# Idle TensorE products placed behind mid-chain semaphores in five norms, one head norm and two routers

## The edit

Every norm behind the memory norm (five of them have transposes) gets a wait for `ms_ready` and four more idle products, between the idle products that were there and the wait for the scaled blocks. Layer 0's head norm gets a wait for `oms_ready` and three idle products. The router runs eight idle products instead of three between the count of places and the gather, in both layers.

```diff
@@ norm_T
                 if n in (N_XA0, N_XA1):
                     late_quarter(n != N_XA0, 0)
                     keep_clock(4)
                 elif n > N_MEM:
                     keep_clock(14)
+                if n > N_MEM:
+                    pe.wait_ge(ms_ready, n + 1)
+                    keep_clock(4)
                 pe.wait_ge(xs_act, n + 1)
                 pe.wait_ge(xs_dve, n + 1)
@@ mixer0
                 ins.then_inc(o_done, 1)
                 fill(3)
+                pe.wait_ge(oms_ready, 1)
+                keep_clock(3)
 
                 pe.wait_ge(on_ready, 1)
@@ moe
                 ins.then_inc(rank_done, 1)
 
-                keep_clock(3)
+                keep_clock(8)
                 pe.wait_ge(hi_split, TB * (L + 1))
```

## The program it belongs to

```python
def rms_norm(x, g):
    y = x * rsqrt(mean(x * x, axis=-1) + EPS)
    return y * g

for i in range(2):
    h = rms_norm(x, norm_mix_g[i])
    x = x + (hgrn_conv_mixer(h, ...) if i == 0 else diff_attention(h, ...))
    x = x + memory_cross_attention(rms_norm(x, norm_xattn_g[i]), mem_n, ...)
    x = x + hierarchical_moe(rms_norm(x, norm_ffn_g[i]), ...)   # router, then 16 experts
return rms_norm(x, final_norm_g)
# in hgrn_conv_mixer: o = rms_norm(o, hg_norm) per head, ahead of the output projection
```

## The kernel as it stood

| what | value |
|---|---|
| median of three runs | 1044.42 us |
| profiled execution: its own time / its span | 1045.56 / 1043.7 us |
| TensorE busy (matmul) | 976.3 us, 94% |
| TensorE share of the chain that ended last | 78% |
| expert weights on that chain (DMA) | 6% |
| granted TensorE clock over the whole run | 0.98 |
| granted clock, 528 to 530 us / 530 to 532 us / 534 to 536 us | 1.00 / 0.58 / 1.00 |
| granted clock, 296.2 to 299.1 us / 299.1 to 305 us / 307 to 309 us | 0.85 / 0.50 / 1.00 |
| granted clock, 791 to 793.7 us / 793.7 to 795 us / 797 to 799 us | 0.90 / 0.50 / 1.00 |
| granted clock, 181 to 183 us / 183 to 185 us | 0.79 / 0.50 |
| share of DMA busy, 284 to 299.1 us / 303 to 309 us | near 1.00 / 0.00 |
| TensorE waits for DMA in layer 1's experts (800 us to the end) | none listed |

### One profiled run, no edit

The page is one execution under the profiler, slowest core; times in us unless marked ns, Lnnn a source line. Parts: engine busy times, 40 slices in busy tenths (PEclk is TensorE's granted clock), DMA queues, the critical chain, the costliest instruction groups (busy, mean ns, idle before and its releaser), DMA issues.

```text
span 1043.7 us, 16114 instructions
## 1 busy us (share of the span) xinstructions
PE 976.3 (94%) x6408; PEld 709.9 (68%) x6420; DVE 352.0 (34%) x725; ACT 341.8 (33%) x598; POOL 306.9 (29%) x293
## 2 busy tenths in 40 slices
PE   5999998999989999988889999999998999999995
PEld 4987897898765555545479878789875555455452
DVE  3251454213272333322330035421327233233234
ACT  5654323445521111101164534444552111111112
POOL 3874752752500000000058800175240000000000
PEclk9999999999979999999999999999998999999999
DMA  9994442232457999999996734233255899999951
GB/s 347 394 289 159 165 161 81 100 143 81 185 218 323 426 423 424 425 426 424 409 378 217 263 111 153 81 118 125 81 205 219 365 427 425 424 422 427 419 241 41
DMA packets 54678, 280.47 MB, mean 269 GB/s; under 512 B 2472, under 2 KB 3504, under 8 KB 38064
## 3 DMA queue, kind: packets, MB, share of 16 engines
q1 hardware_dynamic: 53088, 276.55, 67.2%
q10 hardware_dynamic: 1488, 2.48, 0.7%
HBM read 275.62 MB, written 1.06 MB: 265 GB/s over the span
## 4 chain that ended last, share of the span: by engine, by line
PE 78%; DMA 8%; DVE 6%; ACT 4%; issue 2%; SPq 1%; POOL 1%; DVEq 0%; ACTq 0%; POOLq 0%
PE ps L1481 23%; PE ps L1765 21%; PE ps L1794 10%; DMA ring<-in_moe_w 6%; PE ps L1497 5%; PE ps L1499 3%; PE ps L1803 2%; PE ps L1710 1%; PE ps L1551 1%; PE ps L1695 1%; PE ps L1453 1%; PE ps L1749 1%; PE ps L1533 1%; PE ps L1776 1%; SPq L524 1%
## 5 line engine op out<-in xcount | busy, mean ns | idle before, releaser
L658 POOL TENSOR_TENSOR arena_r<-ring,arena_r 128x512 fp32r<-128x512 f32 x112 | 145.4, 1307 | 182.9 <-ACT arena_r L708 176.7
L1765 PE MATMUL ps<-ring,arena 128*64 128x256 f32 x1536 | 176.4, 384 | 5.3 <-DMA ring<-in_moe_w 5.3
L1765 PEld LDWEIGHTS ps<-ring,arena 128*64 128x64 f32 x1536 | 109.9, 138 | 71.6 <-issue 21.3
L621 POOL COPY arena<-arena 128x256 f32 x64 | 23.9, 400 | 408.3 <-PE ps L1765 303.0
L658 POOL TENSOR_TENSOR vmem_r<-ring,kmem_r 128x512 fp32r<-128x512 f32 x80 | 106.4, 1344 | 77.2 <-ACT kmem_r L708 72.9
L1794 PE MATMUL ps<-ring,xs 128*64 128x512 f32 x384 | 87.7, 598 | 4.8 <-DMA ring<-in_moe_w 3.1
L708 ACT ACTIVATE arena_r<-ring 128x512 fp32r<-128x512 f32 x112 | 68.8, 633 | 65.8 <-PE ps L1481 65.8
L1349 DVE SCALAR_TENSOR_TENSOR hT_r<-ps,st,hT_r 64x512 fp32r<-64x512 f32 x64 | 48.0, 750 | 124.8 <-ACT hT_r L927 123.7
L934 ACT ACTIVATE xs<-ps 128x256 f32<-128x256 f32 x32 | 12.3, 383 | 222.4 <-PE ps L1765 222.3
L1481 PE MATMUL ps<-arena_r,hT_r 128*128 128x512 f32 x256 | 70.7, 396 | 2.2 <-issue 2.2
L708 ACT ACTIVATE kmem_r<-ring 128x512 fp32r<-128x512 f32 x80 | 49.3, 629 | 57.2 <-PE ps L1481 56.9
(11 more groups left out here) (304 smaller groups left out, 1536.1 us busy)
## 6 DMA issues: line engine op xcount, KB each, us to landing
ring<-in_moe_w SPq DMA_DIRECT2D x66, 2048.0 KB, 19.4
spare<-in_moe_w SPq DMA_DIRECT2D x10, 2048.0 KB, 17.5
arena<-in_moe_w SPq DMA_DIRECT2D x10, 2048.0 KB, 22.5
extra<-in_moe_w SPq DMA_DIRECT2D x10, 2048.0 KB, 22.3
ring<-in_even_w_in SPq DMA_DIRECT2D x6, 2048.0 KB, 20.9
ring<-in_xa_wkv SPq DMA_DIRECT2D x6, 2048.0 KB, 11.5
ring<-in_odd_w_qkv SPq DMA_DIRECT2D x6, 2048.0 KB, 23.6
ring<-in_xa_wq SPq DMA_DIRECT2D x4, 2048.0 KB, 8.9
```

The costliest lines, as they stand in the source:

```text
L621: g_.tensor_copy(hsel[:, k, (e % 2) * CAP:(e % 2 + 1) * CAP], hd[:, k, bass.ds(at, CAP)]).then_inc(hsel_ready, 1)
L658: g_.tensor_tensor(lo, ring[:, slot(L, u), k * 512:(k + 1) * 512], hi.bitcast(F32), ALU.subtract).then_inc(piece_lo, 1)
L1765: ins = t.matmul(bank(to)[64 * c:64 * c + 64, r * S:(r + 1) * S], tokens[:, k, :], w[:, k, c, :], start=(k == 0), stop=(k == KD - 1))
```

## Expected

Where the change acts, TensorE waits for short VectorE and ScalarE chains; products spare only the half clock afterwards. 1.5 + 2.3 + 0.5 - 0.4, about 4 us of 1044.4, gave 1040.5 us, 1036.5 to 1045 in 8 of 10 cases.

## Timing with the edit

Change in run time: -0.24%.

The kernel after the change takes 1041.29 us (median of 20 runs, 1038.95 to 1043.40), the one before 1043.69 us (20 runs, the three from ahead of the prediction among them). The ratio is 0.9976 with a 95% interval of 0.9966 to 0.9986: about 2.4 us faster.

The account below looks back on a forecast made before the run.

Parts of the forecast that it names:

- 1.5 us, nearly sure: Layer 1's first norm: four products in the 2.75 us gap keep full clock for the 16 transposes, winning 1.5 us.
- under 1 us: Layer 1's first norm: idle time of TensorE that four products would leave of the 2.75 us gap.
- 2.3 of 4.2 us: Both routers: eight products spare half clock at the gather; 2.8 us in layer 0 and 1.4 us in layer 1 winnable.
- A little over half: Routers: weight given to eight products keeping the gather's clock despite 1.8 us left idle; 2.3 us of 4.2.
- Heads: 0.5 us: Behind layer 0's heads: about 1 us may be won, but the second gap of 1.80 us stays, so 0.5 us.
- Cross-attention norms: 0.4 us lost: Ahead of both cross-attention norms: four products, 0.85 us, delay the transposes by up to 0.2 us, twice.
- Feed-forward norms: nothing: Feed-forward norms: no gain, as 1.54 us idle before their transposes did no harm.
- All of it reaches the end: Whole kernel: all gain reaches the end; DMA idle at 303 to 309 us, layer 1's experts wait for no DMA.
- The slower way: Both cross-attention norms: clock falls anyway, half-clock products delay each 1.7 us, 1048 us; slower by over 0.5%: chance 0.07.

## Review

### Why the prediction held in its direction and range, and where its terms did not

The forecast was 1040.5 us (1036.5 to 1045), 4 us below 1044.4; 2.4 us were measured (1043.69 to 1041.29 us), ratio 0.9976 (0.9966 to 0.9986). That the sum lies no further off is in part luck: 0.5 us won behind the heads and 0.4 us lost ahead of cross-attention both did not come, and cancel.

**Main cause.** TensorE spends less time at half clock, because the gaps ahead of the routers' gathers and of layer 1's first transposes are partly filled. Time at half clock (twice what the granted clock lacks of 1.00, times the span) averaged 38.2 us over 35 executions before and 23.0 us over 20 after; on one chip 37.3 and 25.0 us. On that chip a line through the executions before gives 0.25 us of time for each us at half clock, by which the 12.3 us less are worth some 3.1 us (an estimate); the medians differ by 2.95 us. The traces show where the clock was kept, with the granted clock of 0.5 us windows added up. In the two routers, from 280 to 310 and from 770 to 810 us, the half clock lasts 17.1 to 23.9 us in five traces with three products and 10.2 to 13.7 us in six traces with eight. At layer 1's first norm it lasts 3.4 and 6.8 us in two of four traces without the products and is absent in all seven with them. The routers' five more products alone gave 0.9977 (0.9964 to 0.9990). With the four of layer 1's first norm they gave 0.9961 (0.9945 to 0.9978) and, on another chip, 0.9953 (0.9939 to 0.9967): these two parts hold the whole gain. They do not simply add up with the rest: the whole change without the routers still had 0.9983 (0.9972 to 0.9994).

**Layer 1's first norm: "1.5 us, nearly sure" is the step that failed, by its size.** The transposes did go from 3.56 to 2.06 us. But 1.5 us was read from their duration and not from when the next stage may begin: with fast transposes TensorE waits another 0.61 us (by the program for VectorE's low parts; the trace names no releaser), and the projection starts 0.65 us sooner. The gap was not left "under 1 us" either: 1.15 us stay ahead of the four products, which wait for the scaled sums, and 0.58 us behind them. And the half clock was no fixture of that gap. Of four traces in which this norm was as before, two had half clock behind 2.75 and 2.74 us idle (3.56 and 3.68 us) and two full clock behind 2.73 and 2.71 us (2.05 and 2.06 us); with the four products all seven traces have full clock. Alone the part measured 0.9989 (0.9975 to 1.0004), 1.1 us at the middle of the interval and perhaps nothing.

**Routers: 2.3 of 4.2 us.** The term's size held, 2.4 us alone (1.0 to 3.8 us). "A little over half" stood for either outcome, and both came: with three products the gather's first eight took 3.38 to 3.75 us in all ten gathers of five traces, with eight products 2.09 to 3.56 us in twelve gathers of six traces, five of them at 2.10 us or less. From the first gather product to the first expert product the means are 9.47 and 8.71 us, 0.76 us per layer or 1.5 us in both. Part of what a fast gather wins is waited away again: in all five at 2.10 us or less TensorE then waits 0.32 to 0.37 us for VectorE's `xs_r`. What the prediction had not seen is why the rest stays: the clock also falls further up. In all 22 routers of the eleven traces it fell somewhere between the logits and the gather: within the logits in seven, in the eleven idle products behind them in four, and in the other eleven 0.3 to 1.5 us after an idle gap of 1.81 or 1.82 us ahead of the count of places. That gap opens where the logits and those eleven products run at full clock. In layer 1 after the change it did, the clock fell at 785 us, and the eight products ran at half clock themselves (3.57 us against 1.89 us) and ended just ahead of the gather, which still took 3.04 us for its first eight. Of seven gathers with eight products behind that gap, three were at full clock (2.10 us) and four took 3.04 to 3.56 us; the five without the gap took 2.09 to 2.71 us.

The Trainium skill's page "TensorE: Matmul & The Clock Gate", section "Back-to-back issue gap", puts an isolated product of 512 columns at 512/1.2 = 427 ns on the low clock and about 216 ns on the high one. The traces agree: the seven steps between eight such products take 0.22 us each at full clock and 0.42 us at half (1.89 and 3.57 us less the length of one such product, 0.38 and 0.63 us, over seven).

**Heads: 0.5 us.** Nothing came: 1.0001 (0.9989 to 1.0013) alone. The gap of 1.80 us behind the head transposes, which the prediction named, stays in every trace. Without the products six of seven traces have half clock about it, for 3.4 us in four and 6.8 us in two; with them two of four have it, both for 6.8 us. From the first product of the projection to the fill that follows it took 21.9 us with full clock, 23.3 to 23.5 us with the short stretch and 24.3 to 24.7 us with the long one.

**Cross-attention norms: 0.4 us lost.** Too much by far: the stretch from the product that fills ahead of the norm to the first transpose went from 5.15 to 5.18 us. The idle products just end when the chain does.

**Feed-forward norms: nothing.** So it was, 1.0011 (0.9998 to 1.0025) alone. But the reason given, that 1.54 us idle ahead of these transposes did no harm, was read too early: with that gap the clock fell in the logits right behind in five of twelve routers (they took 4.17 to 4.49 us instead of 3.65 us), with the products in two of ten (4.14 and 4.46 us). Where it did not, it fell further down, between the logits and the gather.

**All of it reaches the end.** In layer 0 it does: from the first expert product to layer 1's first norm 220.96 us passed before, 221.15 us with the routers alone and 221.41 us after, so an earlier start is passed on but for 0.5 us at most. No wait for DMA in layer 1's experts came up in the traces after either. But from layer 1's first expert product to the kernel's last ones the whole change took 230.55 us, against 229.73 us before, and 232.45 us in a second trace: in these two traces 0.8 and 2.7 us of the gain were lost there, 0.6 and 2.5 us of them in the two-column product behind the branch of an expert, which came late for a reason that the traces don't name.

**The slower way**, idle products at half clock that delay the transposes, did not come about at either cross-attention norm. Products at half clock were seen in the routers, where they ended in time.

**What the sum rested on.** It was read from one execution as if its half-clock stretches stood there each time. Between executions of one and the same kernel they move: half clock from 25.0 to 48.1 us in 35 executions, with the time following at 0.20 us per us. The same page of the Trainium skill, in its section "What's actually happening", says that the window of the activity monitor runs free and does not start anew with a kernel, so that the point of change varies between runs; the spread here fits that. Section "Terms" of that page of the Trainium skill prices time at the low clock by what the clock lacks, which at 1.2 GHz is half. The traces agree where TensorE was busy throughout: in layer 1's attention 3.4 us at half clock cost 1.6 us. Over whole executions the line gives 0.20 us per us (0.25 us in 29 other executions), and the measurement decides: part of the half-clock time lies in waits. Behind the heads it began up to 1.7 us ahead of the first product, and idle products that took 3.57 us at half clock still ended ahead of the gather.

### What to carry to other kernels

An idle product buys clock and not time. Value it by how much sooner the next stage may start, not by the shorter duration of what it speeds up, and by how often the clock is low there over many executions. Idle products behind a gap may run at half clock themselves and not bring the clock back in time (four of seven gathers here), so find the gap behind which the clock falls first. Test parts alone and together: here two of the parts did at least as well as the whole. Compare stretches at half clock over many executions, not in two traces.

### What the runs showed of the hardware that was not expected

The same gap has two outcomes: behind 2.71 to 2.75 us idle the 16 transposes took 2.05, 2.06, 3.56 or 3.68 us in four traces. Behind 1.80 us idle the first two products of the output projection took 0.70 or 1.19 us with the same idle products ahead. A stretch at half clock in layer 1's attention (664 us) came and went with no change near it, and cost about 1.6 us: the stage from the first product of the projection to the next norm's transposes took 171.88 to 171.97 us in the seven traces that have it, and 170.27 to 170.30 us in three that have not and start the stage at full clock. An idle gap of 1.81 or 1.82 us ahead of the count of places had the clock fall 0.3 to 1.5 us after it in 11 of 11 cases, while about the 1.80 us idle at the heads three of eleven traces kept full clock.
